# A hybrid convolution and pooling trunk on eight cores: v and x on another queue, v through DRAM, a third u buffer, short left products and a new opening

## The diff under test

The transfers of v leave SyncE. Before, v went from `vph` to `v_ch` in 8 transfers per group e, issued by SyncE. Now ScalarE issues one transfer that writes v to a tensor in DRAM (`vd`) and, some steps later, one that reads it back. The stores and the reloads of x between tiles are also issued by ScalarE, the reloads later than before. u has three buffers instead of two. The parameters are loaded ahead of x; at the start TensorE multiplies the matrix of ones with itself 100 and 25 times into a bank that nothing reads; the norm sums of the first tile, and some others, are placed otherwise. The pooling product with the left block covers the first 16 columns of a block instead of 128. The weight loads of the two folding stages (g = 0 and 2) are ordered otherwise.

```diff
+U_BUF = (0, 1, 2, 0, 1, 0, 1, 0)
+U_OLD = (7, 6, 2, 0, 1, 3, 4, 5)
+def u_old(n, e):
+    old = U_OLD[e]
+    return 8 * (n - (old >= e)) + old + 1
...
+    vd = nc.dram_tensor("vd", [8, 8, 128, S], BF16, kind="Internal").ap()
...
+        u_sb.append(rbreg[:, 1024:1024 + 4 * US].bitcast(BF16).rearrange("r (p s) -> r p s", p=P))
... (TensorE: pool)
-                    left = b > 0 or t > 0
+                    left = (b > 0 or t > 0) and a < 16
...
-                        mm = q.matmul(out=o, lhsT=lt[:, e * 128:e * 128 + 128], rhs=PM[:, 4 + e // 2, a:],
-                                      start=False, stop=True)
+                        mm = q.matmul(out=o[:, 0:16 - a], lhsT=lt[:, e * 128:e * 128 + 128],
+                                      rhs=PM[:, 4 + e // 2, a:16], start=False, stop=True)
... (TensorE: order)
+            def turn_over(n):
+                for _ in range(n):
+                    q.matmul(out=ps[6][:, 0:128], lhsT=ones[:], rhs=ones[:], start=True, stop=True)
             q.wait_ge(g_const, 1)
+            turn_over(100)
...
                         rms(0, 0, 0)
+                        turn_over(25)
...
-                            if g == 0 and c == 0:
-                                rms(0, 0, 1 + e)
-                            elif L == 0 and c == 0 and e == 1:
+                            if g == 0 and (c, e) in ((0, 0), (1, 0)):
+                                rms(0, 0, 1 + c)
+                            elif L == 0 and t and c == 0 and e == 1:
                                 rms(t - 1, 4, 2)
...
-                        if L == 3 and t + 1 < NT and (c, e) == (0, 3):
+                        if L == 3 and t + 1 < NT and (c, e) == (0, 5):
                             rms(t + 1, 0, 2)
-                        if c and e == (3 if L == 3 and t + 1 < NT else 1):
+                        if c and e == (3 if L == 3 and t + 1 < NT else 2 if c == 1 and is_conv(g) else 1):
                             rms(t, L + 1, c - 1)
... (ScalarE)
+            def v_out(g, e):
+                n, w, a = conv_no(g), e % 2, zs(g)
+                q.wait_ge(v_ph, 4 * (8 * n + e) + 4)
+                q.dma_start(out=vd[e].rearrange("g r s -> r g s")[:, :, a:],
+                            in_=vph[w][:, :, a:]).then_inc(d_vw[w], 16)
+            def v_in(g, e):
+                n, w, a = conv_no(g), e % 2, zs(g)
+                q.wait_ge(d_vw[w], 16 * (4 * n + e // 2 + 1))
...
+                q.dma_start(out=v_ch[:, e, :, a:],
+                            in_=vd[e].rearrange("g (c p) s -> (g c) p s", p=P)[:, :, a:]).then_inc(d_v[e], 16)
...
                             tanh_b(g, e, c)
+                            if c == 1:
+                                if e >= 3:
+                                    v_in(g, e - 3)
+                                if L == 0 and t:
+                                    store_x(q, t - 1, (e - 2) // 2, e % 2)
                         square_v(g, e - 2)
+                        v_out(g, e - 2)
...
                             silu_z(g, c, e)
                             if c == 0 and e == 0:
                                 square_v(g, 6)
+                                v_out(g, 6)
+                                v_in(g, 5)
                             if c == 0 and e == 1:
                                 square_v(g, 7)
+                                v_out(g, 7)
                             if c == 0 and e == 3:
                                 ln_root(g)
+                                v_in(g, 6)
+                                v_in(g, 7)
+                            i = 8 * c + e - 12
+                            if L == 0 and t and i >= 0 and i % 2 == 0:
+                                load_x(q, t, i // 4, i // 2 % 2)
... (VectorE: evict_v)
-                    q.wait_ge(d_v[(e - 2) % 8], 128 * (n + (e >= 2)))
+                    q.wait_ge(d_vw[w], 16 * (4 * n + e // 2))
... (SyncE)
-            def shuffle_v(g, e):
...
-                for gr in range(8):
-                    q.dma_start(out=v_ch[16 * gr:16 * gr + 16, e, :, a:], in_=vph[w][:, gr, a:]).then_inc(d_v[e], 16)
...
-            load_x(0, 0, 0)
-            load_x(0, 0, 1)
             q.dma_start(out=prm[:], in_=prm_d[:]).then_inc(d_prm, 16)
-            for c in range(1, 3):
+            for c in range(3):
                 for i in range(2):
-                    load_x(0, c, i)
+                    load_x(q, 0, c, i)
...
                         shuffle_u(g, e)
-                        shuffle_v(g, e - 2)
-                        if L == 0 and t and e == 3:
-                            for c in range(1, 3):
-                                for i in range(2):
-                                    store_x(t - 1, c, i)
-                        if L == 0 and t and e >= 5:
-                            for i in range(2):
-                                load_x(t, e - 5, i)
-                    shuffle_v(g, 6)
-                    shuffle_v(g, 7)
                     ln_rows(g)
```

More of the change, by code:

```diff
@@ L289, in build_program @@
         d_uph = [sem(f"d_uph{i}") for i in range(2)]
+        d_vw = [sem(f"d_vw{i}") for i in range(2)]
         d_v = [sem(f"d_v{i}") for i in range(8)]
@@ L332, in bank, with load_x, store_x @@
             return ps[PLACE[(kind,) + key] % 4]
+        def load_x(q, t, c, i):
+            if t:
+                q.wait_ge(d_o[c], 32 * t)
+            a = SKIP_AB[0] if t == 0 and c == 0 else 0
+            src = x_d[:, t, XOFF[c]:XOFF[c] + 8 * N[c]].rearrange("r (k n) -> r k n", k=NQ)
+            q.dma_start(out=x_sb[c][:, 4 * i:4 * i + 4, a:],
+                        in_=src[:, 4 * i:4 * i + 4, a:]).then_inc(d_x[c][i], 16)
+        def store_x(q, t, c, i):
+            q.wait_ge(v_fin, 24 * t + 8 * c + 4 * i + 4)
+            a = HALO if t == 0 and c == 0 else 0
+            dst = out_d[:, t, XOFF[c]:XOFF[c] + 8 * N[c]].rearrange("r (k n) -> r k n", k=NQ)
+            q.dma_start(out=dst[:, 4 * i:4 * i + 4, a:],
+                        in_=x_sb[c][:, 4 * i:4 * i + 4, a:]).then_inc(d_o[c], 16)
         def tensor_program(q):
@@ L591, in history_in @@
             def history_in(g, e):
-                n, w, j = conv_no(g), e % 2, layer(g)[2]
+                n, j = conv_no(g), layer(g)[2]
                 if layer(g)[1] == 0 and g and e == 0:
                     q.wait_ge(v_hn, hn_no(g, 0) + 8)
[L595 to L598, removed]
+                if layer(g)[1] == 0 and g and e == 2:
+                    q.wait_ge(v_hn, hn_no(g, 2) + 8)
+                if n and e == 2:
+                    q.wait_ge(v_n2, 12 * n)
+                m = u_old(n, e)
+                if m > 0:
+                    q.wait_ge(d_uph[(m - 1) % 2], 128 * ((m - 1) // 2 + 1))
+                    q.wait_ge(a_ho, m)
+                q.activation(out=u_sb[U_BUF[e]][:, :, 0:HC], in_=hist[j][:, e, :, :], func=AF.Copy).then_inc(a_hi, 1)
             def history_out(g, e):
-                w, j = e % 2, layer(g)[2]
+                j = layer(g)[2]
                 q.wait_ge(v_u, EVICT[("a", g, e, 2)])
-                q.activation(out=hist[j][:, e, :, :], in_=u_sb[w][:, :, S:S + HC], func=AF.Copy).then_inc(a_ho, 1)
+                q.activation(out=hist[j][:, e, :, :], in_=u_sb[U_BUF[e]][:, :, S:S + HC], func=AF.Copy).then_inc(a_ho, 1)
             def silu_z(g, c, e):
@@ L621, in square_v @@
                 q.activation(out=sqph[:, :, a:], in_=vph[e % 2][:, :, a:], func=AF.Square).then_inc(a_vsq, 1)
+            def v_out(g, e):
[6 more added lines that the diff above has]
+                q.wait_ge(d_vw[w], 16 * (4 * n + e // 2 + 1))
+                if e == 0 and g:
+                    t, L, j = layer(g)
+                    q.wait_ge(m_pool, 24 * n)
+                    if L == 0:
+                        q.wait_ge(d_prev[1], 16 * t)
+                    else:
+                        q.wait_ge(d_prev[0], 16 * (t + 1))
+                q.dma_start(out=v_ch[:, e, :, a:],
+                            in_=vd[e].rearrange("g (c p) s -> (g c) p s", p=P)[:, :, a:]).then_inc(d_v[e], 16)
             def ln_root(g):
@@ L660, in scalar_program @@
                     history_in(g, 1)
+                    if g == 0:
+                        root(0, 0, 1)
                     for c in range(3):
@@ L663, in scalar_program @@
                             tanh_b(g, e, c)
[L664 to L669, removed]
+                            if g == 0 and (c, e) == (0, 0):
+                                for k in range(NQ):
+                                    square_x(0, 0, 2, k)
+                            elif g == 0 and (c, e) == (0, 1):
+                                root(0, 0, 2)
+                            elif L == 0 and t and c == 0 and e == 1:
                                 root(t - 1, 4, 2)
@@ L767, in make_u @@
             def make_u(g, e, c):
-                n, w, m = EVICT[("b", g, e, c)], e % 2, 8 * conv_no(g) + e
+                n, m = EVICT[("b", g, e, c)], u_old(conv_no(g), e)
                 width = wab(g, c)
```

(49 more changed lines are left out.)

## What the kernel has to compute

```python
def conformer_conv_branch(h, w_in, dw, dw_b, ln_g, ln_b, w_out):
    a, b, z = jnp.split(h @ w_in, 3, axis=-1)
    u = a * jax.nn.sigmoid(b)
    u = causal_depthwise_conv(u, dw, width=31) + dw_b      # called v in the kernel
    u = layernorm(u, ln_g, ln_b)
    return (jax.nn.silu(u) * jax.nn.silu(z)) @ w_out

def multiscale_pool_branch(h, w_in, w_grp, b_grp, scale, w_out):
    u, z = jnp.split(h @ w_in, 2, axis=-1)
    # four groups of 256 channels, windows w = 2, 4, 8, 16:
    d = causal_mean(u, w) - u ; y = d @ w_grp[g]
    y = (concat(y) + b_grp) * scale * jax.nn.silu(z)
    return y @ w_out
```

## Where the time went without the edit

| what | value |
|---|---|
| time, median of 3 runs | 2089.19 us (2088.24 to 2102.55) |
| the profiled execution: its own time / span of its slowest core | 2101.95 us / 2100.3 us |
| TensorE (PE) busy | 1949.3 us, 93% of the span |
| VectorE (DVE), ScalarE (ACT), GpSimd (POOL) busy | 899.2, 818.8, 642.8 us |
| chain that ended last | PE 69%, SyncE's queue (SPq) 11%, DVE 8%, issue 5%, DMA 3%, ACT 3% |
| queue q1 (all but the weight loads) | 133760 packets, 103.76 MB, 18.5% of 16 engines |
| packets under 512 B | 118864 of 182267 |
| PE of line 359 (sums of squares) waited for ACT's squares | 49.8 us in 26 waits, longest 21.7 us |
| PE of line 390 (convolution) waited for DVE's eviction of v | 22.5 us in 8 waits |
| PE of line 390 waited for a DMA of u | 17.8 us in 7 waits |
| PE of line 371 (a and b) waited for DVE's making of u | 30.5 us in 13 waits |

### One profiled run, no edit

One profiled execution on the slowest core, in us unless ns is written; L12 is line 12 of the kernel. 1 busy time (PEld: TensorE's weight loads), 2 busy tenths in 40 slices (PEclk: granted clock), 3 DMA queues, 4 the chain that ended last, 5 costly groups with the idle time before them and its releaser, 6 DMA issues.

```text
span 2100.3 us, 35194 instructions; the slowest of 8 cores (2066.4 to 2100.3 us)
## 1 busy us (share of the span) xinstructions
PE 1949.3 (93%) x12025; PEld 1101.0 (52%) x12176; DVE 899.2 (43%) x1413; ACT 818.8 (39%) x1379; POOL 642.8 (31%) x466
## 2 busy tenths in 40 slices
PE   4989999897999998899999999999899999999997
PEld 1655455465445555544546644545554454664453
DVE  3324724442742732381352283264238135228335
ACT  4124533312645421453332363542245333236333
POOL 3671040265011077214017401106811401740100
PEclk9999999998999999999999999999999999999998
DMA  9584322557542258532245453325953224541312
GB/s 216 115 149 91 74 46 41 89 115 133 172 77 48 61 92 212 157 70 46 46 74 101 76 187 61 51 41 110 227 162 64 45 41 79 99 98 43 61 26 111
DMA packets 182267, 199.79 MB, mean 95 GB/s; under 512 B 118864, under 2 KB 131280, under 8 KB 178768
## 3 DMA queue, kind: packets, MB, share of 16 engines
q0 software_dynamic: 48336, 93.77, 26.5%
q1 hardware_dynamic: 133760, 103.76, 18.5%
HBM read 221.37 MB, written 21.04 MB: 115 GB/s over the span
## 4 chain that ended last, share of the span: by engine, by line
PE 69%; SPq 11%; DVE 8%; issue 5%; DMA 3%; ACT 3%; DVEq 0%; ACTq 0%
PE ps L432 20%; PE ps L489 14%; PE ps L371 13%; PE ps L446 10%; SPq L1085 6%; PE ps L390 4%; SPq L1100 4%; PE ps L359 3%; DVE slot L749 3%; DMA creg<-creg 2%; PE ps L469 1%; DVE x L851 1%; PE ps L473 1%; ACT sq L566 1%; PE ps L407 1%
## 5 line engine op out<-in xcount | busy, mean ns | idle before, releaser
L371 PE MATMUL ps<-slot,wr 128*128 128x512 bf16 (+3 forms) x2258 | 472.4, 366 | 36.6 <-DVE creg L774 30.5
L954 POOL TENSOR_TENSOR cw<-band,prm_sb 128x2560 bf16<-128x2560 f32 x96 | 451.1, 4724 | 159.8 <-DVE x L758 63.5
L432 PE MATMUL ps<-slot,wr 128*128 128x512 bf16 (+4 forms) x2258 | 468.2, 357 | 2.4
L945 POOL DMA_DIRECT2D wr<-w x308 | 165.6, 548 | 933.9 <-PE ps L489 412.6
L371 PEld LDWEIGHTS ps<-slot,wr 128*128 128x128 bf16 x2304 | 226.8, 99 | 260.5 <-issue 55.9
L432 PEld LDWEIGHTS ps<-slot,wr 128*128 128x128 bf16 x2304 | 219.3, 98 | 191.2 <-issue 0.4
L774 DVE SCALAR_TENSOR_TENSOR creg<-tmp,ps 128x512 bf16<-128x512 f32 (+2 forms) x144 | 91.0, 636 | 411.4 <-ACT tmp L588 399.2
L838 DVE SCALAR_TENSOR_TENSOR slot<-ps,bs,slot 128x512 bf16<-128x512 f32 (+2 forms) x144 | 99.9, 694 | 368.3 <-ACT slot L614 335.9
L614 ACT ACTIVATE slot<-ps 128x512 bf16<-128x512 f32 (+4 forms) x288 | 157.1, 550 | 243.7 <-PE ps L432 241.5
L489 PE MATMUL ps<-vreg,wr 128*128 128x512 bf16 (+3 forms) x1152 | 228.5, 358 | 6.0 <-DVE x L851 3.4
L566 ACT ACTIVATE sq<-x 128x512 bf16<-128x512 f32 (+3 forms) x312 | 170.0, 581 | 164.0 <-DVE x L853 82.1
(11 more groups left out here) (58 smaller groups left out, 1494.9 us busy)
## 6 DMA issues: line engine op xcount, KB each, us to landing
wr<-w POOLq DMA_DIRECT2D x308, 256.0 KB, 5.7
creg<-creg SPq DMA_DIRECT2D x384, 45.0 KB, 2.6
wr<-wps POOLq DMA_DIRECT2D x48, 256.0 KB, 3.3
vreg<-creg SPq DMA_DIRECT2D x256, 44.0 KB, 2.7
x<-x SPq DMA_DIRECT2D x10, 1024.0 KB, 9.3
out<-x SPq DMA_DIRECT2D x10, 1024.0 KB, 4.0
band<-band SPq DMA_DIRECT2D x48, 160.0 KB, 5.6
rb<-lnd SPq DMA_DIRECT2D x12, 512.0 KB, 5.9
```

The source lines that it names most:

```text
L371: mm = q.matmul(out=o[:, 0:wab(g, c)], lhsT=wr[:, w, k * 128:k * 128 + 128], rhs=hn(g, c)[:, k, lo(g, c):], start=(k == 0), stop=(k == NQ ...
L432: mm = q.matmul(out=o[:, 0:wzo(g, c)], lhsT=wr[:, w, k * 128:k * 128 + 128], rhs=hn(g, c)[:, k, zo(g, c):], start=(k == 0), stop=(k == NQ ...
L945: q.dma_start(out=wr[:, n % NS, :], in_=piece).then_inc(d_w[n % NS], 16)
L954: q.tensor_tensor(out=cw[2 * (e % 2) + h].rearrange("r g (c i) -> r g c i", i=P), in0=half_band.rearrange("r (g i) -> r g i", i=P).unsquee ...
```

## Forecast, written ahead of the run

TensorE was taken to bound the kernel, 1949.3 of 2100.3 us busy. Opening 9, convolution stages 22, norm sums 4 and pooling products 7 sum to 42, hence 2047 us, range 2022 to 2078.

## On the chip

The kernel now needs 0.73% less time.

The changed kernel took 2088.44 us (median of 18 runs), the kernel before in the same series 2094.36 us; the ratio, which leaves disturbed runs out, is 0.9927, interval 0.9906 to 0.9949. That is 0.7% less, where 2% less was forecast. In the profiled execution (2085.57 us, span 2083.9 us) cores 6 and 7 ran at a granted clock of 0.81, which is neither of the two levels (full and half), from 71.7 to 232.7 us but for one fall to half, and took 2084 and 2079 us where the other six took 2049 to 2061. Ten of the 18 executions have cores with a mean clock of 0.960 to 0.969, as these two have; the five in which every core has 0.975 or more took 2064 to 2072 us, and on another chip the unaltered kernel, whose profile has no such stretch, came to 0.986 (0.9835 to 0.9885). So the change is worth 1.4%, about 29 us, where no core shows the stretch, and 15 us as first measured.

The account below looks back on a forecast made before the run.

Parts of the forecast that it names:

- the strongest way against it: Convolution steps: ScalarE waits in order for v's store before the tanh; at 2 us per step about 2140 us; slower 0.08.
- a step still has over 10 us of slack on ScalarE: Convolution steps: over 10 us of ScalarE slack per step, a reason given for holding the slower outcome unlikely.
- each of 48 steps at 2 us: Convolution steps: if ScalarE's wait for v's store costs 2 us in each of 48 steps, about 2140 us.
- The forecast's other reason: Convolution steps: x's loads leave that stretch, so the slower outcome is held unlikely; no size of its own.
- about 49,000 more were forecast: v's way through DRAM: v moves twice, adding about 49,000 small packets where transfer engines are already 0.68 to 0.90 busy.
- 22 us for halving SyncE's issues: Six convolution stages: SyncE's sixteen issues of 0.6 us and more per step are halved, winning 22 us, clock included.
- The opening was forecast at 9 us: First 60 us: parameters first and the later columns' norm put behind a projection win 9 of 29.1 us idle.
- The wait that the forecast counted: First 60 us: ScalarE's first square waits for the parameters, queued behind x; part of the 9 us term.
- raise the clock before the real work: Opening: products of the constant ones raise the clock before the real work, from 0.94; counted with the 9 us.
- The forecast's 0.94: First 60 us of the kernel before: the clock read as 0.94, which the products of ones were to raise.
- forecast at 7 us, with 25 as the bound by columns: Pooling: 512 left products shrink from 128 to 16 columns; up to 25 us by columns alone, 7 counted for weight loads.
- The norm sums placed later were forecast at 4 us: Sums of squares: placing norm sums later wins 4 us of the 49.8 us for squares.

## Looking back

### Why the prediction was only half right

The forecast was faster, by 42 us to 2047; the change brought about 29 us on a second chip (0.986 of the kernel before) and 15 us as first measured (0.9927). In the first profile two cores of one die ran at a granted clock of 0.81 for 161 us; the other 14 us are put down to that stretch, and its cause is open. The five of the first 18 executions whose cores show no such low mean clock took 2064 to 2072 us, inside the forecast's 2022 to 2078.

The main cause of the shortfall is ScalarE standing still for the landing of v's store. The forecast named this mechanism as the strongest way against it and counted nothing for it, because "a step still has over 10 us of slack on ScalarE". That is the step that failed. The slack was a sum of busy times; ScalarE takes its instructions in order, and a wait for a transfer in front of a tanh holds that tanh however much slack the step has: in one step it stood for 13.5 us, and TensorE behind it for 9.9. Nor does it happen in each of 48 steps at 2 us: it happens once in each of four of the six convolution stages (0, 2, 4 and 8 of the twelve passes of a layer over a tile, 4 and 8 in front of a tanh, 0 and 2 in front of an eviction of z; TensorE idle for 8.9, 6.0, 9.9 and 8.8 us on core 1), where the store lands after 12 to 19 us instead of 4. The forecast's other reason, that the loads of x leave that stretch, is true, but the stores of x stay in it, and the weight loads, which took 82% of the transfer engines' time while such a store was on its way. The cost of the packets themselves was put too high: about 49,000 more were forecast, the page has 15,900 more (198138 for 182267).

With the read of v issued by SyncE and one step later, the changed kernel without the products of ones took 2037.3 instead of 2068.1 us, on one chip in the same rounds: 30.8 us. With only this moved the whole change reaches 2040.1 us, below the 2047 that was forecast. That it is the queue and not the later step is not shown apart.

The convolution stages were forecast at 22 us for halving SyncE's issues. SyncE's queue did leave the chain (11% to 0%). Stages 6 and 10, where no x moves, give 17.7 us; stages 2, 4 and 8 give 4.9, and 29.1 with v's read moved; stage 0 gave nothing. So the five later stages gave 22.6, and that this is the forecast's 22 is luck: without the new wait they give about 46, and the wait took half of it. The third buffer of u came with the same change; in stages 6 and 10 TensorE's waits for u (5.7 us together) and for v's eviction (7.0) both went to nothing (means over the cores), and no run shows which part is the buffer's and which the queue's.

The opening was forecast at 9 us, and that term had the wrong sign: with all of stage 0 it lost 11. The first projection starts 3.3 us earlier (23.4 for 26.7 us), since the wait for the parameters, which ended at 16.1 us, was only replaced by one for x; the squares of its second half start at 14.65 us:

```profile
14.65 2.08 ACT L605 ACTIVATE sq<-x 128x480 bf16<-128x480 f32 x4 [0.47 <-DMA x<-x]
```

And stage 0 is 14.3 us longer. The wait that the forecast counted did go: TensorE's waits for squares in stage 0 fell from 6.1 to 0.8 us in the mean over the cores. But those for the norm and for u rose from 7.1 to 13.5, and those for z's eviction by ScalarE, the wait told above, from nothing to 6.6. The new order of the norm is 6.2 us of the 14.3: the norm now falls into GpSimd's band building, two norm products take 8.42 us and not 1.42, and u waits behind them. With that building held back until 8 more norm products were done, and nothing else changed, stage 0 went from 240.0 to 233.8 us (244.0 in the changed kernel on a second chip). A page of the Trainium skill bears on this: "SBUF — State Buffer", section "Who interferes with whom", says that a VectorE instruction with two inputs in SBUF contends with a GpSimd instruction that reads SBUF, that this is an exclusive lock, and that the order of issue decides who is held. The trace agrees: the norm has x and the root in SBUF; its two products, 0.74 us each when alone, began at 33.73 and 36.95 us and ended at 37.03 and 42.15, just after the two instructions of the building (36.48 and 41.60). In the kernel before, the making of u, with one input in the accumulators' memory, ran inside the building in 0.66 us:

```profile
33.29 9.39 POOL L954 TENSOR_TENSOR cw<-band,prm_sb 128x2560 bf16<-128x2560 f32 x2 [3.24 <-DMA band<-band]
...
37.25 0.66 DVE L774 SCALAR_TENSOR_TENSOR creg<-tmp,ps 128x480 bf16<-128x480 f32 x1 [5.96 <-ACT tmp L588]
```

ScalarE's wait is 3.9 us more of stage 0 by one pair of runs (v's read moved, on another chip) and 8.8 by the other (both without the products of ones, on one chip); what is left of the 14.3 us is not settled.

The products of ones were to raise the clock before the real work. They do raise it, and it falls again in the idle time that follows them. Core 1 of the changed kernel, by stretch and by instruction:

```profile
0.00:10.00 10.00, 5.62 (x59) 5.65 (x60) 0.17 (x1) 0.00 (x0) 2.88 (x15) 1.00 0.78 170
10.00:20.00 10.00, 5.59 (x57) 3.60 (x54) 0.00 (x0) 5.45 (x9) 1.05 (x2) 0.83 1.01 309
...
4.38 8.09 PE L528 MATMUL ps<-ones 128*128 128x128 bf16 x100 [4.38 <-POOL rb L1060]
16.87 3.10 PE L390 MATMUL ps<-sq,ones 128*128 128x480 bf16 x8 [4.41 <-ACT sq L605]
```

The first 59 products take 0.095 us each, the other 41, up to 12.47 us, 0.060; then TensorE is idle for 4.41 us, and the clock record falls to 0.5 at 16.1 us. The forecast's 0.94 for the first 60 us of the kernel before was no measure of this: the rows read 1.00 also where no product has run yet, as in its first 20 us on core 1. Put into the kernel before, the products changed nothing (1.000 of its time); taken out of the changed kernel neither (2072.6 against 2071.2 us).

The pooling products were forecast at 7 us, with 25 as the bound by columns; they gave 16.4. That the direction was right and the size was not is due to the price of a 16-column product, which no row showed. From its start to that of the next it takes 0.026 us on core 1, and one of 128 columns 0.056; 512 times the difference is 15 us, near the measured 16.4. The Trainium skill ("TensorE: Matmul & The Clock Gate", section "Back-to-back issue gap") gives, for isolated products, about 25 ns for 1 to 64 columns; by that page's figure the estimate would have been 512 times 30 ns, 15 us. The trace agrees with it, although each product here has weights of its own.

The norm sums placed later were forecast at 4 us. In stages 3 and 7, where they moved, TensorE's idle time is 2.5 and 2.7 us after and 2.4 and 2.7 before, and in stages 6 and 10 its waits for squares are 2.2 us together after and before: nothing.

Summed over these terms the stages gave 28 of the 42 us: the opening fell 20 short and the norm sums 4, the pooling products gave 9 more, and the convolution stages came out by the luck told above.

### What to carry to other kernels

Before a transfer is issued from an engine that computes, ask what that issue waits for: a wait for another transfer's landing goes in front of every later instruction of the engine, and its price is the worst landing of the stage, not the median and not the engine's busy share. Put a read that waits for a write on a queue whose next duties can wait, and let it lag a step; both together were worth 30.8 us here. And when the order of an opening is changed, see which other engine's long instruction the moved work falls into.

### What the runs showed of the hardware that was not expected

Two cores of a die ran at a granted clock of 0.81 from 71.7 to 232.7 us, at neither of the two levels, in the profiled execution of the changed kernel on the first chip, and cores with a like mean clock (0.960 to 0.969) stand in ten of its 18 executions there; in no profile of the later runs, of the same kernel too, did any core show it. Its cause was not found. One measurement can so hide half of what a change brings: 0.9927 and 0.986 are the same program.

A 128x128 product of 16 columns leaves room for the next after 0.026 us, one of 128 columns after 0.056 us, both with weights of their own.

v's store of 324 to 352 KB, which lands after 4.6 us in the median of core 1, took 16.3, 12.4, 19.0 and 18.2 us once in each of the stages 0, 2, 4 and 8. In stages 4 and 8 it took 17.9 and 18.2 us also with the read of v issued by SyncE, and TensorE did not stand still for it.
